# Later output transposes, waits by use, half-bank score slots and feature-major stored keys in a hybrid encoder layer

**Profile.** How to read it: one execution, slowest core, us unless ns; L and a number is a source line. 1 busy time by engine, 2 the same in 40 slices (tenths; PEclk the granted TensorE clock), 3 DMA queues, 4 the chain that set the end, 5 groups by cost and what they waited for, 6 DMA issues and landing times.

```text
span 4228.9 us, 71906 instructions; the slowest of 8 cores (4217.7 to 4228.9 us)
## 1 busy us (share of the span) xinstructions
PE 3996.2 (94%) x23928; PEld 2008.2 (47%) x23928; DVE 1887.0 (45%) x3404; ACT 1626.6 (38%) x3087; POOL 385.8 (9%) x610
## 2 busy tenths in 40 slices
PE   5899899999999999999999999999999999999888
PEld 2444344444445444444444444454444444445445
DVE  2444444444444444444354444444444454444443
ACT  3344234342333434343243434334243434434221
POOL 1111101001010101001010100101010010101000
PEclk9899999999999999999999999999999999999999
DMA  8698767564453536445463634535353443535647
GB/s 172 131 172 192 187 162 219 160 195 161 145 194 130 195 133 202 141 142 192 144 199 125 205 134 156 179 127 197 141 200 136 161 164 132 188 135 185 166 131 236
DMA packets 122429, 704.64 MB, mean 167 GB/s; under 512 B 13536, under 2 KB 18656, under 8 KB 62048
## 3 DMA queue, kind: packets, MB, share of 16 engines
q1 hardware_dynamic: 108528, 625.33, 43.6%
q0 software_dynamic: 13296, 67.38, 10.1%
q10 hardware_dynamic: 256, 7.34, 0.6%
HBM read 691.31 MB, written 83.39 MB: 183 GB/s over the span
## 4 chain that ended last, share of the span: by engine, by line
PE 87%; DVE 4%; issue 3%; ACT 2%; DMA 2%; POOL 0%; SPq 0%; DVEq 0%; ACTq 0%; POOLq 0%
PE psd L373 55%; PE psd L380 23%; PE psT L419 3%; PE psS L399 3%; PE psO L439 2%; DMA wsc<-wring 1%; PE psd L388 1%; ACT pr L658 1%; DMA xbuf<-xp 1%; DVE psS L779 1%; DVE arena L923 0%; ACT junk L620 0%; PE psT L462 0%; DVE on L845 0%; DMA wring<-wsc 0%
## 5 line engine op out<-in xcount | busy, mean ns | idle before, releaser
L373 PE MATMUL psd<-xT,wring 128*128 128x512 bf16 (+1 forms) x10880 | 2435.9, 376 | 30.6 <-DVE va L904 23.5
L373 PEld LDWEIGHTS psd<-xT,wring 128*128 128x128 bf16 x10880 | 1022.0, 98 | 1100.5 <-issue 73.8
L380 PE MATMUL psd<-wring,arena 128*128 128x512 bf16 x2904 | 670.3, 379 | 11.1 <-DVE arena L923 11.1
L658 ACT ACTIVATE pr<-psS,nmx 128x640 bf16<-128x640 f32 (+5 forms) x512 | 375.9, 734 | 559.9 <-DVE nmx L779 373.7
L919 DVE SCALAR_TENSOR_TENSOR sa<-sa,psd 128x512 f32<-128x512 f32 (+1 forms) x374 | 251.1, 671 | 645.7 <-ACT sa L727 644.6
L666 ACT ACTIVATE pT<-psT 128x640 bf16<-128x640 bf16 (+4 forms) x512 | 325.6, 636 | 522.9 <-PE psT L419 490.6
L779 DVE CUSTOM_DVE_ANT_1 psS<-psS,bias 128x640 f32<-128x640 f32 x336 | 278.2, 828 | 437.7 <-PE psS L399 437.5
L727 ACT ACTIVATE sa<-psd 128x512 f32<-128x512 f32 (+1 forms) x374 | 217.8, 582 | 540.9 <-PE psd L373 441.2
L380 PEld LDWEIGHTS psd<-wring,arena 128*128 128x128 bf16 x2904 | 267.6, 98 | 291.1 <-issue 13.6
L380 PE MATMUL psd<-wring,xT 128*128 128x512 bf16 x1728 | 387.5, 382 | 3.2 <-POOL xT L1020 1.6
L1010 POOL TENSOR_SCALAR vae<-var 128x1 f32<-128x1 f32 x198 | 60.3, 305 | 2920.0 <-ACT junk L620 2919.1
(11 more groups left out here) (89 smaller groups left out, 2601.5 us busy)
## 6 DMA issues: line engine op xcount, KB each, us to landing
wring<-wsc SPq DMA_DIRECT2D x390, 1024.0 KB, 5.0
wring<-wsc SPq DMA_DIRECT2D x91, 768.0 KB, 4.4
wring<-wt POOLq DMA_DIRECT2D x52, 1024.0 KB, 11.6
xbuf<-xp SPq DMA_DIRECT2D x64, 512.0 KB, 9.4
yp<-xbuf SPq DMA_DIRECT2D x64, 512.0 KB, 8.4
xst<-xp SPq DMA_DIRECT2D x60, 512.0 KB, 10.0
wsc<-wring SPq DMA_DIRECT2D x26, 1024.0 KB, 10.4
wring<-wt POOLq DMA_DIRECT2D x11, 768.0 KB, 9.2
```

Source lines behind the costliest of these rows:

```text
L373: ins = e.matmul(psf[b].ap(0, [[1, g.n]]), lhsT=wu(k0 + kc, c0, 128), rhs=rhs.ap(kc * 512, [[1, g.n]]), start=(kc == 0), stop=(kc == nk - 1))
L380: ins = e.matmul(psf[b].ap(0, [[1, 512]]), lhsT=lhs.ap((k0 + kc) * 512 + sub * 128, [[1, 128]]), rhs=wu(kc, 0, 512), start=(first and kc = ...
L658: e.activation(out=pr[k % 2].ap(c0, [[1, w]]), in_=slot(g.t, k).ap(c0, [[1, w]]), func=AF.Exp, scale=-1.0, bias=nmx.ap(k % 2, [[1, 1]]), a ...
```

**Timings so far.**

- time, median of 3: 4226.99 us (4226.64 to 4228.08)
- the profiled execution: 4230.45 us
- its span (slowest core): 4228.9 us
- TensorE matmuls (PE): 3996.2 us busy, 94%
- VectorE (DVE): 1887.0 us, 45%
- ScalarE (ACT): 1626.6 us, 38%
- GpSimd (POOL): 385.8 us, 9%
- chain that ended last: PE 87%, DVE 4%, issue 3%, ACT 2%, DMA 2%

**Task.**

```python
D_MODEL, BATCH, SEQ, DEC_BATCH, DEC_SEQ = 1024, 32, 2048, 32, 64
CHUNK, N_HEADS, HEAD_DIM, CONV_DIM, D_FF = 64, 8, 64, 512, 2816

def mixer(xn, conv_prefix, attn_fn, w_in, w_conv, w_conv_out, w_attn_out, w_out):
    cb, cc, ch, q, k, v, ga, gb = jnp.split(xn @ w_in, splits, axis=-1)
    cv, conv_state = causal_conv(cc * ch, conv_prefix, w_conv)
    ya = (cb * cv) @ w_conv_out
    o, new_k, new_v = attn_fn(heads(q), heads(k), heads(v))   # own chunk + 8 before, + relative bias
    yb = o.reshape(B, L, ATT_DIM) @ w_attn_out
    merged = jax.nn.sigmoid(ga) * ya + jax.nn.sigmoid(gb) * yb
    return merged @ w_out, conv_state, new_k, new_v           # k[:, -512:], v[:, -512:] of each sequence

x = x + mixer(rmsnorm(x, g_mix), ...)
h = rmsnorm(x, g_ffn)
x = x + (jax.nn.silu(h @ w1) * (h @ w3)) @ w2
y = rmsnorm(x, g_final)
```

**Patch.**

- Attention steps are placed by new formulas. In prompt tiles the heads come every 11/4 positions, not 23/8, and the output transposes 7 positions after the last head's scores, not 5. In body -1 the transposes come 3 heads behind the scores and the values 4, not 2 and 3. In the sample tile T and V come one position later. `pr` has three buffers.
- Before the FFN, TensorE waits no more for queries, keys and values together; the first S waits for queries and keys, the first V for the values. The down projection waits at each group of channels for those channels, not at the start for all 22.
- All first tiles of a sequence (`ti == 0`) keep their scores left-aligned in half of `psS` (one bank), two heads in turn; a score row is then one matmul. The projections always turn on four banks.
- Stored keys come from the feature-major group: ScalarE copies its bank to the staging buffer, then VectorE to `kT`; outputs `kp` and `kn` are feature-major and are transposed on the host.
- VectorE does the attention steps of a convolution position (`ch`) before that position's convolution, not after.

```diff
     if t < 0:
-        for k in range(36):
-            p = min(last, (k * 27) // 32)
-            at[p] += [(name, k - d) for d, name in ((0, "S"), (2, "T"), (3, "V")) if 0 <= k - d < 32]
-            if k >= 4 and (k - 4) % 8 == 7:
-                at[p].append(("O", (k - 4) // 8))
+        for k in range(37):
+            p = min(last, (k * 27) // 34)
+            if k >= 5 and (k - 5) % 8 == 7:
+                at[p].append(("O", (k - 5) // 8))
+            at[p] += [(name, k - d) for d, name in ((4, "V"), (3, "T"), (0, "S")) if 0 <= k - d < 32]
         return at
     if t + 1 < SAMPLE:
         for k in range(32):
-            p = (k * 23) // 8
+            p = (k * 11) // 4
             for d, name in ((4, "V"), (3, "T"), (0, "S")):
                 at[p + d].append((name, k))
             if k % 8 == 7:
-                at[p + 5].append(("O", k // 8))
+                at[p + 7].append(("O", k // 8))
         order = {"O": 0, "V": 1, "T": 2, "S": 3}
     else:
...
-            for d, name in ((3, "V"), (2, "T"), (1, "N"), (0, "S")):
-                at[p + d if p + d < len(segs) else last].append((name, k))
+            for d, name in ((4, "V"), (3, "T"), (1, "N"), (0, "S")):
+                at[p + d].append((name, k))
...
+def band(g, k):
+    return (640 if g.ti else 128 * (k // 8 + 1)) if g.prompt else 576
+
 def score_pieces(g, s):
-    cuts = sorted({0, 512 - 128 * s, 512, 640} if g.ti else {512 - 128 * s, 512, 640})
+    if not g.ti:
+        return [(0, 128 * (s + 1), g.half * 512)]
+    cuts = sorted({0, 512 - 128 * s, 512, 640})
...
-        pr = [sbt(f"pr{i}", [128, 640], BF16) for i in range(2)]
+        pr = [sbt(f"pr{i}", [128, 640], BF16) for i in range(3)]
...
-        psS = [pst("psS", 1024)[0], psf[2]]
+        psS, _ = pst("psS", 1024)
+        psN = [TT(psS.h, [128, 1024], 512 * i) for i in range(2)]
...
-        def slot(t, k):
-            return psS[k % 2 if t == 0 else 0]
+        def slot(g, k):
+            return psN[k % 2] if g.prompt and g.ti == 0 else psS
...
 (TensorE)
-                c["bank"] = (b + 1) % c["banks"]
+                c["bank"] = (b + 1) % 4
...
                     if what == "S":
+                        if k == 0:
+                            e.wait_ge(s_q, 8 * g.t + 8)
+                            e.wait_ge(s_kT, 4 * g.t + 4)
...
                     elif what == "V":
+                        if k == 0:
+                            e.wait_ge(s_va, 4 * g.t + g.subs)
...
-                    if nx.storing:
-                        for sub in range(nx.subs):
-                            b = turn((s_st, n_st[t + 1, "k", sub]), "kst", t + 1, sub)
-                            close(tokens(wu, sub, xT0, 0, 8, b), "kst", t + 1, sub)
...
                     free(t, "v")
-                    e.wait_ge(s_q, 8 * (t + 1) + 8)
-                    e.wait_ge(s_kT, 4 * (t + 1) + 4)
-                    e.wait_ge(s_va, 4 * (t + 1) + nx.subs)
...
+                        if hf == 0 and sub == 0:
+                            e.wait_ge(s_hh, 22 * t + k0 + nk)
                         if kg == 0:
-                            if hf == 0 and sub == 0:
-                                e.wait_ge(s_hh, 22 * t + 22)
                             turn((s_x2, 8 * t + g.subs * hf + sub + 1), "w2", t, hf, sub)
...
 (ScalarE)
                     if nx.storing:
-                        for sub in range(nx.subs):
-                            store_copy(t + 1, "k", sub, bank("kst", t + 1, sub))
+                        for m in range(4):
+                            store_copy(t + 1, "k", m, bank("k", t + 1, m), nx.n)
...
 (VectorE)
                     for m in range(4):
                         src = bank("k", t + 1, m)
+                        if nx.storing:
+                            e.wait_ge(s_st, n_st[t + 1, "k", m])
...
                     elif seg[0] == "ch":
+                        steps(t, pos)
                         cb = seg[1]
...
-                    steps(t, pos)
+                    if seg[0] != "ch":
+                        steps(t, pos)
```

More of the change, by code:

```diff
@@ L186, in build_program @@
     convo = dout("convo", [128, 64])
-    kp = dout("kp", [PB, KVR, AD])
+    kp = dout("kp", [PB, AD, KVR])
+    kn = dout("kn", [AD, SB * SL])
     vp = dout("vp", [PB, KVR, AD])
@@ L315, in build_program @@
             if g.storing:
-                for which in ("k", "v"):
-                    for sub in range(g.subs):
-                        n_st[g.t, which, sub] = k = k + 1
+                for m in range(4):
+                    n_st[g.t, "k", m] = k = k + 1
+                for sub in range(g.subs):
+                    n_st[g.t, "v", sub] = k = k + 1
         w_here, casts, loads = {}, [0] * NS, [0] * NS
@@ L328, in build_program @@
         for (t, which, sub), k in n_st.items():
-            per_buf[(k - 1) % 4] += 1 if t < SAMPLE else 2
+            per_buf[(k - 1) % 4] += 1 if t < SAMPLE or which == "k" else 2
             st_dma[k] = per_buf[(k - 1) % 4]
-        def slot(t, k):
-            return psS[k % 2 if t == 0 else 0]
+        def slot(g, k):
+            return psN[k % 2] if g.prompt and g.ti == 0 else psS
         def tensor_program(e):
-            c = {"pe": 0, "bank": 0, "banks": 2}
+            c = {"pe": 0, "bank": 0}
             held = {}
@@ L392, in scores @@
             def scores(g, k):
-                ps = slot(g.t, k)
-                open_bank(("S", k % 2 if g.t == 0 else 0), (s_ex, UB[g.t] + k + 1))
+                ps = slot(g, k)
+                for i in [k % 2] if g.prompt and g.ti == 0 else range(2):
+                    open_bank(("S", i), (s_ex, UB[g.t] + k + 1))
                 if g.prompt:
@@ L415, in turn_probabilities @@
                     e.wait_ge(s_p, k + 1)
-                p = pr[k % 2]
+                p = pr[k % 3]
                 if g.prompt:
-                    for j in range(0 if g.ti else 4 - k // 8, 5):
+                    for j in range(band(g, k) // 128):
                         ins = e.transpose(out=psT.ap(j * 128, [[1, 128]]), in_=p.ap(j * 128, [[1, 128]]),
@@ L434, in values @@
                     e.wait_ge(s_pt, UB[g.t] + k + 1)
-                    js = list(range(0 if g.ti else 4 - s, 5))
-                    for j in js:
-                        b = s - 4 + j
+                    nj = band(g, k) // 128
+                    for j in range(nj):
+                        b = s + 1 - nj + j
                         vb = g.half * 4 + b if b >= 0 else (1 - g.half) * 4 + 4 + b
@@ L440, in values @@
                                        rhs=va.ap(vb * 512 + h * 64, [[1, 64]]),
-                                       start=(j == js[0]), stop=(j == 4), skip_group_check=True)
+                                       start=(j == 0), stop=(j == nj - 1), skip_group_check=True)
                 else:
@@ L594, in tensor_program @@
                     steps(t, pos)
-                if t < 0:
-                    held[2] = held[3] = (s_ex, 32)
-                    c["banks"] = 4
         def scalar_program(e):
@@ L635, in bank, with store_copy @@
                 return psf[BANK[name]]
-            def store_copy(t, which, sub, src):
-                k = n_st[t, which, sub]
+            def store_copy(t, which, part, src, n):
+                k = n_st[t, which, part]
                 if k > 4:
                     e.wait_ge(d_st[(k - 1) % 4], 16 * st_dma[k - 4])
-                e.activation(out=st[(k - 1) % 4].ap(0, [[1, 512]]), in_=src.ap(0, [[1, 512]]),
+                e.activation(out=st[(k - 1) % 4].ap(0, [[1, n]]), in_=src.ap(0, [[1, n]]),
                              func=AF.Copy).then_inc(s_st)
@@ L648, in steps @@
                         e.wait_ge(s_mx, UB[g.t] + k + 1 if g.prompt else UB[g.t] + 2 * k + 2)
[L649 to L652, removed]
+                        if k >= 3:
+                            e.wait_ge(s_pe, PEN["T", g.t, k - 3])
+                        w = band(g, k)
                         if g.prompt and k % 8 == 0 and 4 * g.t + k // 8 >= 2:
@@ L657, in steps @@
                         col = k % 16 if g.prompt else k % 2
-                        e.activation(out=pr[k % 2].ap(c0, [[1, w]]), in_=slot(g.t, k).ap(c0, [[1, w]]), func=AF.Exp,
+                        e.activation(out=pr[k % 3].ap(0, [[1, w]]), in_=slot(g, k).ap(0, [[1, w]]), func=AF.Exp,
                                      scale=-1.0, bias=nmx.ap(k % 2, [[1, 1]]), accum_out=rs.ap(col, [[1, 1]])).then_inc(s_ex)
@@ L664, in steps @@
                         if g.prompt:
-                            c0 = 0 if g.ti else 512 - 128 * (k // 8)
-                            e.activation(out=pT[k % 2].ap(c0, [[1, 640 - c0]]), in_=psT.ap(c0, [[1, 640 - c0]]),
+                            e.activation(out=pT[k % 2].ap(0, [[1, band(g, k)]]), in_=psT.ap(0, [[1, band(g, k)]]),
                                          func=AF.Copy).then_inc(s_pt)
@@ L719, in scalar_program @@
                     for sub in range(nx.subs):
```

(42 more changed lines are left out.)

**Predicted.** TensorE was taken to bound the kernel, busy nearly all of the span. Terms 32, 5, 42, 21, 11, 16 and 12 sum to 139 us; less 17 given back leaves 122, hence 4105 us, range 4075 to 4145.

**After the run.** New time over old: 0.9647, so faster.

| | before | after |
|---|---|---|
| time, median | 4227.47 us (4226.64 to 4228.08, 4 runs) | 4078.51 us (4074.87 to 4081.19, 4 runs) |
| slowest core's span, profiled | 4228.9 us | 4073.3 us |
| TensorE matmuls busy | 3996.2 us, 94% | 3940.6 us, 97% |
| chain that ended last | PE 87%, DVE 4%, issue 3%, ACT 2%, DMA 2% | PE 93%, DMA 2%, issue 2%, DVE 1%, ACT 1% |

The ratio is 0.9647, 95% interval 0.963 to 0.9664: 149 us less. TensorE's idle time on the slowest core fell by 100.0 us (232.7 to 132.7), its busy time by 55.6 us. In some executions of these kernels the cores of one die ran at a lower clock for some or all of the time, so times are compared over executions without that, and a profiled execution by the median of its eight cores.

A forecast was written before the change was run, and what follows sets the result against it.

The forecast's parts named there:

- stored keys from the feature-major group: In the five storing tiles, 144 token-major key matmuls of 512 columns go, at 0.224 us each: 32 us.
- output transposes two positions later: Output transposes waited 43.4 us for the normalized outputs, about 1.4 us each; two positions are over 3 us: 42 go.
- waits for values and FFN channels by use: FFN's first group no longer waits for value copies: 21 of 23.5 us; down projection starts with 8 of 22 channels: 11.
- sample tile, transposes a position later: In the sample tile the transposes come a position later: 16 us of TensorE's waits go.
- body -1 (placement, banks, half-bank slots): In the prologue, four projection banks, half-bank slots and transposes a head later give about 12 us.
- 96 score matmuls merged: In the four first tiles, narrow score matmuls merge into wider neighbours, at most 0.19 us each, columns stay: 5 us.
- held back for new waits: 17 us given back: value copies or single transpose bank waited for next, stored keys passing ScalarE first, early-tile weight loads.
- The doubt that ScalarE ahead of VectorE on the key banks would cost something: Stored keys now pass ScalarE before VectorE copies them; one reason for the 17 us given back, without its own size.
- The feared wait of most probability transposes for the single bank (4242 us): Closer-packed heads make most probability transposes wait, 0.3 us for each of 512 heads: 154 us, 4242 us; slower given 0.04.

**Why the prediction came near, and where its terms missed.**

The forecast was 4105 us with a range of 4075 to 4145; the kernel took 4078.5, inside the range near its fast end. 122 us were forecast and 149 came. The main cause is that TensorE asks later for work that it used to wait for: on the slowest core its idle time fell from 232.7 to 132.7 us. The two largest parts are the waits by use (put back alone, they cost 44 us) and the later output transposes with the new spacing of the heads (put back alone, 43 us). TensorE's busy time fell by 55.6 us, of which 30.6 are the dropped key matmuls. Most of the rest is clock: the stretches at 1.2 GHz in place of 2.4, counted while TensorE was busy, cost the slowest core 41.2 us before and 17.7 after. As (1 - granted clock) times the duration, idle time included, they come to 51.1 and 29.2 us on the median core. The Trainium skill, TensorE: Matmul & The Clock Gate, section Terms, prices throttled time in the same way, by time x (1 - K/N), half of it at these two levels; the records of the kernel before and of the changed one show 0.5 and 1.0 as the only levels.

A body, below, is the stretch that holds the FFN of one tile and the attention of the next; body -1 is the start, with the first tile's attention alone, and a storing body is one whose next tile's keys are stored.

| part | forecast, us | measured, us | how |
|---|---|---|---|
| stored keys from the feature-major group | 32 | 33 | token-major groups put back alone, growth of the five storing bodies |
| output transposes two positions later (and heads every 11/4) | 42 | 43 | put back alone, median core |
| waits for values and FFN channels by use | 21 + 11 | 44 | put back alone, median core |
| sample tile, transposes a position later | 16 | 16 | its row of waits is gone; that body is 21.3 us shorter, 3.3 of them keys |
| body -1 (placement, banks, half-bank slots) | 12 | 21 | its duration, 165.2 to 144.5 us; placement alone 16.6 |
| 96 score matmuls merged | 5 | 0 | put back alone, 0.1 us or less in each of three bodies |
| held back for new waits | -17 | 0 to -6 | the parts sum to 157, the median core gained 151 |

- **Keys: right.** The forecast priced the second, token-major computation of the stored keys, 144 matmuls of 512 columns, at 0.224 us each. With it put back alone, a storing body grew by 7.0 us where 32 matmuls at 0.216 are 6.9. The doubt that ScalarE ahead of VectorE on the key banks would cost something was unfounded: TensorE idled 3.5 us in such a body with either form.
- **Output transposes: right.** The forecast took 42 us from the waits of the output transposes for the normalized outputs, by placing them two positions later. 43.4 us of such waits became 0.9. The old positions of the prompt tiles put back cost 43 us, the wait returning 31 times at 1.7 us. The move leaves a small new wait behind, on the copy of the probabilities out of the shared transpose bank, 29 times 0.27 us.
- **Waits by use: right mechanism, too small.** 32 us were forecast from the waits of the kernel before, 21 for the values ahead of the FFN and 11 for the 22 FFN channels ahead of the down projection. Put back into the changed kernel, the wait for all 22 channels costs 18.4 us, not 11.1, and the wait on the values 23.1; TensorE's idle time grew by 40.5 us, and with a little of the clock the kernel took 44 us more. The parts overlap here: putting back either the positions or the waits lengthens a quiet body by 2.8 or 2.6 us, and the two together took only 4.8 from it.
- **Start: the size missed.** 12 us were forecast, with four projection banks named first. Body -1 lost 20.7 us. Two projection banks put back alone cost 1.5 at most, which is within the spread of the cores. The old placement of the heads put back alone costs 16.6, half idle time and half slower matmuls: its transposes wait 21.7 us for ScalarE's copy out of the one transpose bank, up to 5.0 at a time, and the clock averages 0.90 over the stretch, against 11.2 us on the same copy, up to 2.5 at a time, and 0.98. The row before showed the clock at 0.86, and the forecast named it but gave it no price of its own. From before to after, body -1 lost 9.8 us of idle time, and its busy time fell from 103.3 to 93.1 us, nearly all of it by the clock.
- **Merged scores: wrong.** 5 us were taken for 96 narrow matmuls, as a guess below the 0.19 us that their group's busy time gives over its count. A score row of a sequence's first tile had been two matmuls with the same weights, and the merged one covers the columns of both. With 24 of them in each of three bodies split again, these took the same time to 0.1 us: here the cost went by columns, and those had stayed. The Trainium skill, TensorE: Matmul & The Clock Gate, section Wait — 56ns, not 53.3ns?, states a fixed cost of about 2.5 ns for each matmul at 2.4 GHz. An estimate from that is 24 x 2.5 ns = 0.06 us in a body; the bodies agree with it.
- **The reserve: too large, with the waits by use one of the two largest misses.** 17 us were kept for waits that would take the place of the old ones, and for weight loads in early tiles. An ordinary body idled 5.6 us of 244.6 before and 0.7 of 239.8 after: next to nothing took the old waits' place. Over the whole span three kinds of wait grew by 10 us together (the values' for the probabilities' copy, those for the transposed rows, and the scores' for their bank). TensorE's waits named after weight loads are 5.3 us in three times, against 2.6 once, all in the last two bodies. In the early tiles it does wait behind the weights, by way of GpSimd and VectorE, but it did so before: 18.8 us in two times, now 16.5. The feared wait of most probability transposes for the single bank (4242 us) did not come: that kind of wait has no row left at all, where it had 15.8 us, all in the start.
- **What was luck.** Without the reserve the sum of 139 us gives 4088 us, 10 from the measured time. That it would have been so near is partly luck: 21 us too little for the waits by use and the start stand against 5 too much for the merged matmuls and 6 by which the parts overlap.

Not tried: the sample tile's positions alone, VectorE's attention steps ahead of the convolution alone, the third probability buffer alone, the half-bank slots alone, whether in the prompt tiles the spacing of the heads or the place of the output transposes removes the wait, and what of the new placement in body -1 (its spacing, its distances or the order within a position) does the work. The sample tile's 16 us are read from the trace, not shown by a run.

**What to carry to other kernels.**

When the bound engine waits many times for about the same short while, ask for that result one or two groups of work later, and wait for a buffer where it is first read. The old rows of waits gave the size of that gain here: 42 and 32 us were read off them, and 43 and 44 came back when the old arrangement was put back. Look first at the row beside it, of the bank or copy that the moved work shares. A narrow matmul with the same weights as the one beside it was worth its columns here, not its group's busy time over its count. And where the granted clock of a stretch is below 1, its waits can cost more than their idle time, as in the start, so the clock needs a term of its own.

**What the runs showed of the hardware that was not expected.**

In the start, from 60 us to the end of body -1 on one core, the clock rose to 0.98 though TensorE still idled 20 of 87 us; with the old placement of the heads put back alone it idled 27 of 102 us and had 0.90. The share of idle time is nearly the same; what differs is the waits, up to 5.0 us at a time with the old placement and up to 2.5 with the new. That fits a loss that goes with long waits close together rather than with idle time as such; no run separates the two further.

In ordinary bodies, where the old positions of the prompt tiles put back brought waits of 2 us and more back, the clock mostly stayed at 1.00. This is body 8 of that run (after the duration: PE, PEld, DVE, ACT and POOL busy, the granted clock, the DMA share and GB/s) and its longest kind of wait:
```profile
2101.90:2344.50 242.60, 238.61 (x1465) 119.82 (x1464) 113.87 (x192) 101.12 (x182) 20.59 (x32) 1.00 0.49 162
...
PE psT L473 <- DVE on L849: 3.4, 2, 2.3
```
That is 4 us idle and a full clock. Yet a single wait of about 2 us can be enough. On the slowest core of the kernel before, the clock fell six times in bodies 3 to 13, at a cost of 1.7 us each, and each time right behind one wait of 1.8 to 2.1 us: four times that of the output transposes for the normalized outputs, once that for the values, once that for the normalized input. With the old positions put back into the changed kernel, each core had 13 waits of 1.8 to 2.7 us in these bodies; on core 4 the clock fell behind two of them, and on three of the eight cores behind none. What decides between the two stays open.
